# Eight-core trunk kernel: another order for the first twelve products, and column products of 64 tokens in the recurrence's chunks

## The edit

The diff does four things. The constants move from GpSimd's queue into the main queue behind unit 1, unit 2 is loaded before the second half of x and unit 3 behind it, and the second half comes in four parts instead of two. ScalarE and VectorE split all blocks of the first half of x before anything else of unit 1 and 2, and square them afterwards; GpSimd sums four blocks of the squares and VectorE the other four, and TensorE takes the sums and the spread of the inverse rms inside the blocks of unit 2, not between units. The token shift becomes a multiply on ScalarE (previous token times mu) and one operation on VectorE (token times 1 - mu, added), with eviction and shift parted by the split of unit u + 2; the preparation of chunk 0 starts one unit earlier, and the start of its inverse moves ahead of unit 11. In the chunks, the products with 128 output rows that form the state's input (`TIT`), the value sums (`nt`) and the key norms become two products of 64 output rows each, twice as many.

```diff
@@ -454,7 +456,7 @@
                 for i in range(units):
                     part_product(t, u + i, a + i, both, n, blocks, ready)
 
-        def half_unit_product(t, u, half):
+        def half_unit_product(t, u, half, between=()):
             slot, a = plan[u][1], u
             t.wait_ge(w_lo, splits_upto(u))
             if a >= 4:
@@ -466,7 +468,11 @@
                 for ww, part in ((WH, 0), (WH, 1), (WL, 0)):
                     m = nc.tensor.matmul(PS[:, acc_bank(a), :], ww[slot][:, w], H[half][:, k, part],
                                          start=k == 0 and ww is WH and part == 0, stop=k == KD - 1 and ww is WL)
-            m.then_inc(unit_done, 1)
+                if k == KD - 1:
+                    m.then_inc(unit_done, 1)
+                for block, product in between:
+                    if block == k:
+                        product()
 
         def copy_lo(act, u, a, n, dst):
 
@@ -507,27 +513,46 @@
             dve.wait_ge(x_rt, half + 1)
             nc.vector.reciprocal(XN[:, half], XN[:, half]).then_inc(x_rn, 1)
 
+        def x_squares_act(act, half, blocks):
+            for k in blocks:
+                nc.scalar.activation(XQ[:, k], XW[half][:, k], ACT.Square).then_inc(x_sq0, 1)
+
         def x_pool(pool):
 
             ch, TT = pool_ch, nc.gpsimd.tensor_tensor
             total = XQ[:, 0]
             for half in two:
-                if half:
-                    pool.wait_ge(x_ss, 1)
-                else:
-                    pool.wait_ge(x_lo, 3)
-                for k in range(1, KD):
+                pool.wait_ge(x_sq0, KD * half + 1)
+                for k in range(1, KD // 2):
                     pool.wait_ge(x_sq0, KD * half + k + 1)
                     ch.step(TT(total, total, XQ[:, k], ALU.add))
                     ch.wait()
                 pool.sem_inc(x_sq, 1)
 
+        def x_upper_dve(dve, half):
+
+            ch, TT = dve_ch, nc.vector.tensor_tensor
+            total = XQ[:, KD // 2]
+            for k in range(KD // 2 + 1, KD):
+                dve.wait_ge(x_sq0, KD * half + k + 1)
+                ch.step(TT(total, total, XQ[:, k], ALU.add))
+                ch.wait()
+            dve.sem_inc(x_up, 1)
+
         def x_sums_pe(t, half):
 
             t.wait_ge(x_sq, half + 1)
+            t.wait_ge(x_up, half + 1)
             for b in range(4):
-                m = nc.tensor.matmul(PS[:, 4, b:b + 1], XQ[:, 0, b * P:b * P + P], ones[:, 0:1], start=True, stop=True)
+                for k in (0, KD // 2):
+                    m = nc.tensor.matmul(PS[:, 4, b:b + 1], XQ[:, k, b * P:b * P + P], ones[:, 0:1], start=k == 0,
+                                         stop=k > 0)
             m.then_inc(x_ss, 1)
+
+        def first_sums_pe(t):
+
+            t.wait_ge(con_in, 16)
+            x_sums_pe(t, 0)
 
         def x_inverse_pe(t, half):
 
@@ -546,23 +571,39 @@
         def pre_mu(m):
             return V_MU + 4 + m
 
+        def pre_parts(u):
+
+            half, m = u // N_PRE, PRE_ORDER[u % N_PRE]
+            return half, m, ST[u % 2], pre_dst(m, half)
+
         def pre_dve(dve, ch, u):
 
-            half, m = u // N_PRE, PRE_ORDER[u % N_PRE]
-            st, dst = ST[u % 2], pre_dst(m, half)
+            half, m, st, _ = pre_parts(u)
             dve.wait_ge(unit_done, u + 1)
             dve.wait_ge(x_ri, half + 1)
-            nc.vector.tensor_tensor(st[:, 1:HALF + 1], PS[:, acc_bank(u), :],
-                                    RI[:, half * HALF:half * HALF + HALF], ALU.mult).then_inc(evicted, 1)
+            if u > 1:
+                dve.wait_ge(pre_done, u - 1)
+            ch.wait()
             if half:
                 ch.step(nc.vector.tensor_copy(st[:, 0:1], EDGE[:, m:m + 1]))
                 ch.wait()
+            nc.vector.tensor_tensor(st[:, 1:HALF + 1], PS[:, acc_bank(u), :],
+                                    RI[:, half * HALF:half * HALF + HALF], ALU.mult).then_inc(evicted, 1)
+
+        def pre_shift_act(act, u):
+
+            half, m, st, dst = pre_parts(u)
+            act.wait_ge(evicted, u + 1)
+            nc.scalar.activation(dst, st[:, 0:HALF], ACT.Copy, scale=VT[:, pre_mu(m):pre_mu(m) + 1]).then_inc(mu_part, 1)
+
+        def pre_shift_dve(dve, ch, u):
+
+            half, m, st, dst = pre_parts(u)
+            dve.wait_ge(mu_part, u + 1)
             dve.wait_ge(evicted, u + 1)
             if not half:
                 ch.step(nc.vector.tensor_copy(EDGE[:, m:m + 1], st[:, HALF:HALF + 1]))
-            ch.step(nc.vector.tensor_tensor(dst, st[:, 0:HALF], st[:, 1:HALF + 1], ALU.subtract))
-            ch.wait()
-            nc.vector.scalar_tensor_tensor(dst, dst, VT[:, pre_mu(m):pre_mu(m) + 1], st[:, 1:HALF + 1], ALU.mult,
+            nc.vector.scalar_tensor_tensor(dst, st[:, 1:HALF + 1], VT[:, V_OM + m:V_OM + m + 1], dst, ALU.mult,
                                            ALU.add).then_inc(pre_done, 1)
 
         def tanh_act(act, half):
...
@@ -769,7 +810,10 @@
         def key_norms_pe(t, e):
             prep_act.wait(t, e, "sq")
             for p in range(4):
-                m = nc.tensor.matmul(PS[:, B_PREP, 2 * p:2 * p + 2], T6[:, p], blk[:, 0:P:RH], start=True, stop=True)
+                for part in two:
+                    rows = half_rows(part)
+                    m = nc.tensor.matmul(PS[rows, B_PREP, 2 * p:2 * p + 2], T6[:, p, rows], blk[:, 0:P:RH],
+                                         start=True, stop=True)
             prep_pe.done(m, e, "n2")
 
         def inverse_norms_pe(t, e):
...
@@ -946,31 +1015,19 @@
 
             def value_sums(heads):
                 for h in heads:
-                    m = MM(PS[:, B_Z, RH * h:RH * h + RH], nt(h), TOK[:, 2, RH * h:RH * h + RH],
-                           start=False, stop=True, skip_group_check=True)
+                    for rows in (top, low):
+                        m = MM(PS[rows, B_Z, RH * h:RH * h + RH], nt(h)[:, rows], TOK[:, 2, RH * h:RH * h + RH],
+                               start=False, stop=True, skip_group_check=True)
                 return m
 
-            def start_inverse(m, pairs):
-
-                for p in pairs:
-                    for q in range(4):
-                        for par in two:
-                            rows, cols = half_rows(par), quarter(q)
-                            last = MM(block_bank((B_T, B_Y)[par], 32)[cols, p], ARBK[rows, m % 2, B_, p, cols],
-                                      ARBK[rows, m % 2, A_, p, cols], start=True, stop=True)
-                return last
-
-            top, low = half_rows(0), half_rows(1)
-            if n == 0:
-                prep_dve.wait(t, n, "b_dec")
-                lev_pe.done(start_inverse(n, range(4)), n, "diag")
             dense_pe(t, n, 0)
             if state:
                 inv_act.wait(t, c, "full")
                 inv_dve.wait(t, c, "tt5")
                 for h in range(8):
-                    m = MM(PS[:, B_M[1], RH * h:RH * h + RH], TIT[:, h], ZZ[:, RH * h:RH * h + RH],
-                           start=True, stop=True)
+                    for rows in (top, low):
+                        m = MM(PS[rows, B_M[1], RH * h:RH * h + RH], TIT[:, h, rows], ZZ[:, RH * h:RH * h + RH],
...
@@ -2084,14 +2132,16 @@
             sp.dma_start(VT[:, 0:V_ROWS], vectors).then_inc(vec_in, 16)
             load_unit(sp, 0)
             for half in two:
-                blocks = KD // len(x_in[half])
                 for q, arrived in enumerate(x_in[half]):
-                    part = slice(blocks * q, blocks * q + blocks)
+                    part = slice(2 * q, 2 * q + 2)
                     sp.dma_start(XW[half][:, part], xw[:, part, half * HALF:half * HALF + HALF]).then_inc(arrived, 16)
                 if half == 0:
                     load_unit(sp, 1)
+                    sp.dma_start(CON[:, :], consts).then_inc(con_in, 16)
+                    load_unit(sp, 2)
+            load_unit(sp, 3)
             sp.dma_start(LOR[:, :], lora).then_inc(lora_in, 16)
-            for u in range(2, FIRST["own"]):
+            for u in range(4, FIRST["own"]):
                 load_unit(sp, u)
                 if u == IN_BODIES + 1:
                     load_own_x(sp)
@@ -2109,7 +2159,6 @@
 
         @block.gpsimd
         def _(pool):
-            pool.dma_start(CON[:, :], consts).then_inc(con_in, 16)
             nc.gpsimd.memset(VT[:, V_EPS:V_EPS + 1], EPS).then_inc(zeros, 1)
             nc.gpsimd.memset(VT[:, V_LEPS:V_LEPS + 1], LNX_EPS).then_inc(zeros, 1)
             nc.gpsimd.memset(ST[0][:, 0:1], 0.0).then_inc(zeros, 1)
...
@@ -2129,37 +2178,44 @@
         def _(act):
             sp = Splits(lambda u: split_hi(act, u))
             act.wait_ge(vec_in, 16)
+            act.wait_ge(zeros, 1)
+            nc.scalar.copy(XN[:, 1, 0:1], VT[:, V_EPS:V_EPS + 1])
             sp.upto(0)
             for k in range(KD):
                 x_hi_act(act, 0, k)
-                nc.scalar.activation(XQ[:, k], XW[0][:, k], ACT.Square).then_inc(x_sq0, 1)
```

(138 more changed lines are left out.)

## What the kernel has to compute

```python
def conv_rwkv_mixer(h, w_in, conv_w, shift_mu, ...):
    proj = h @ w_in                      # h = rms_norm(x, norm_mix)
    pa, pb = proj[..., :A_COLS], proj[..., A_COLS:]
    ...
    pb_prev = jnp.pad(pb, ((0, 0), (1, 0), (0, 0)))[:, :-1]
    pb = pb + (pb_prev - pb) * shift_mu  # token shift
    r, k, v, w_lr, a_lr, g_lr = jnp.split(pb, ...)
    w = -jax.nn.softplus(-(w0 + jnp.tanh(w_lr) @ w_decay2)) - 0.5
    decay = jnp.exp(-jnp.exp(w))
    a = jax.nn.sigmoid(a0 + a_lr @ w_aaa2)
    kk = hs(k * k_k)
    kk = kk / jnp.maximum(jnp.linalg.norm(kk, axis=-1, keepdims=True), 1e-12)
    k = k * (1.0 + (a - 1.0) * k_a)
    out = rwkv7_scan(r_h, hs(decay), k_h, v_h, -kk, kk * a_h)
    ...
```

## Baseline

| | value |
|---|---|
| time, median of 3 runs (lowest, highest) | 773.76 us (770.78, 802.03) |
| the profiled execution's own time | 776.95 us |
| its span on the slowest core (core 2) | 775.4 us |
| busy share TensorE / VectorE / ScalarE / GpSimd | 91% / 68% / 52% / 22% |
| chain that ended last: TensorE / VectorE / issue / ScalarE | 73% / 14% / 7% / 4% |
| 0 to 20 us: TensorE busy, granted clock, DMA rate | 5.78 us, 1.00, 233 GB/s |
| 20 to 40 us | 15.53 us, 0.83, 176 GB/s |
| 40 to 60 us | 16.46 us, 0.92, 61 GB/s |
| 60 to 80 us | 17.46 us, 0.76, 97 GB/s |
| 80 to 100 us | 20.00 us, 0.99, 55 GB/s |
| 100 to 120 us | 14.68 us, 0.87, 78 GB/s |
| 180 to 240 us | 58.09 us, 1.00, 64 GB/s |

### One profiled run, no edit

One profiled execution on the slowest core, in us unless ns is written; L12 is line 12 of the kernel. 1 busy time (PEld: TensorE's weight loads), 2 busy tenths in 40 slices (PEclk: granted clock), 3 DMA queues, 4 the chain that ended last, 5 costly groups with the idle time before them and its releaser, 6 DMA issues.

```text
span 775.4 us, 23968 instructions; the slowest of 8 cores (760.7 to 775.4 us)
## 1 busy us (share of the span) xinstructions
PE 705.0 (91%) x9498; PEld 608.4 (78%) x9498; DVE 527.1 (68%) x828; ACT 406.2 (52%) x745; POOL 171.7 (22%) x186
## 2 busy tenths in 40 slices
PE   2788988999999999989998899999999876899998
PEld 1567867777788879877786799999999873577886
DVE  3568495767656563767535489887677783589996
ACT  4253343544443543444134368776555665688874
POOL 2422002161321200313305033221000533012200
PEclk9897998999999996999998699999999995799999
DMA  8512203101032110111112458777877792499993
GB/s 233 189 56 82 81 29 99 46 15 57 4 111 58 57 59 29 59 57 31 57 30 69 167 172 254 228 232 206 254 225 221 220 326 84 122 298 315 337 316 104
DMA packets 32493, 108.40 MB, mean 140 GB/s; under 512 B 3424, under 2 KB 5728, under 8 KB 32384
## 3 DMA queue, kind: packets, MB, share of 16 engines
q1 hardware_dynamic: 32176, 105.99, 44.1%
q0 software_dynamic: 208, 0.88, 0.4%
HBM read 106.24 MB, written 0.52 MB: 138 GB/s over the span
## 4 chain that ended last, share of the span: by engine, by line
PE 73%; DVE 14%; issue 7%; ACT 4%; DMA 1%; DVEq 1%; POOL 0%; SPq 0%; ACTq 0%; POOLq 0%
PE ps L429 14%; PE ps L1927 12%; PE ps L431 6%; PE ps L630 6%; PE ps L905 5%; PE ps L627 4%; PE ps L467 4%; DVE w_lo L402 3%; PE ps L949 2%; PE ps L445 2%; PE ps L944 2%; DMA x_first_half<-xw 1%; PE ps L791 1%; PE ps L1131 1%; PE ps L1064 1%
## 5 line engine op out<-in xcount | busy, mean ns | idle before, releaser
L402 DVE TENSOR_TENSOR w_lo<-w_raw,w_hi 128x1024 fp32r<-128x1024 f32 x172 | 213.5, 1253 | 71.7 <-ACT w_hi L397 68.2
L397 ACT CAST w_hi<-w_raw 128x1024 fp32r<-128x1024 f32 x172 | 179.9, 1049 | 84.6 <-PE ps L467 31.4
L429 PE MATMUL ps<-h,w_hi 128*128 128x384 f32 (+1 forms) x296 | 83.5, 359 | 0.0
L429 PE MATMUL ps<-hidden,w_hi 128*128 128x384 f32 x256 | 74.3, 364 | 0.0
L431 PE MATMUL ps<-h,w_lo 128*128 128x192 f32 (+1 forms) x296 | 72.6, 245 | 0.0
L467 PE MATMUL ps<-h_first_half,w_hi 128*128 128x512 f32 x144 | 52.3, 448 | 22.2 <-DVE h_first_half L503 18.6
L630 PE MATMUL ps<-own_x,w_own 128*128 128x196 f32 x272 | 60.8, 351 | 4.1 <-DVE own_t L604 3.0
L431 PE MATMUL ps<-hidden,w_lo 128*128 128x192 f32 x256 | 64.4, 252 | 0.0
L431 PEld LDWEIGHTS ps<-h,w_lo 128*128 128x128 f32 x296 | 56.6, 191 | 0.0
L429 PEld LDWEIGHTS ps<-h,w_hi 128*128 128x128 f32 x296 | 55.6, 188 | 0.1
L467 PEld LDWEIGHTS ps<-h_first_half,w_hi 128*128 128x128 f32 x144 | 30.6, 220 | 31.4 <-issue 25.2
(11 more groups left out here) (322 smaller groups left out, 1571.5 us busy)
## 6 DMA issues: line engine op xcount, KB each, us to landing
w_raw<-weights SPq DMA_DIRECT2D x172, 512.0 KB, 5.9
w_own<-weights SPq DMA_DIRECT2D x17, 512.0 KB, 3.8
x_first_half<-xw SPq DMA_DIRECT2D x4, 512.0 KB, 11.3
x_second_half<-xw SPq DMA_DIRECT2D x2, 1024.0 KB, 18.6
own_x<-xw SPq DMA_DIRECT2D x2, 392.0 KB, 3.6
constants<-consts POOLq DMA_DIRECT2D x1, 768.0 KB, 9.4
residual<-xw SPq DMA_DIRECT2D x1, 768.0 KB, 5.3
lora_w<-lora SPq DMA_DIRECT2D x1, 512.0 KB, 20.7
```

What stands on the lines that cost most here:

```text
L397: nc.scalar.copy(WH[slot][:, :], WR[raw][:, :]).then_inc(w_hi, 1)
L402: nc.vector.tensor_tensor(WL[slot][:, :], WR[raw][:, :], WH[slot][:, :].bitcast(F32), ALU.subtract).then_inc(w_lo, 1)
L429: nc.tensor.matmul(pair, WH[slot][:, w], both(k), start=first and k == 0, stop=False, skip_group_check=True)
```

## A guess before measuring

TensorE, with 73% of the chain that ended last, was taken as the bound; about 22 us from the first units and 12 us from the chunks, 34 us off 773.8, gave about 740 us, range 726 to 757.

## On the chip

Change in run time: -1.2%.

The changed kernel took 763.76 us (median of 10 runs, 761.00 to 769.43) against 773.21 us: a ratio of 0.9876 (95% interval 0.985 to 0.9902), 1.2% faster. The forecast was 740 us. The profiled execution took 766.11 us, with a span of 764.6 us on its slowest core (core 4).

What follows compares the result with a forecast made beforehand.

Steps and rivals of the forecast that it cites:

- the first units: Start, before the first body's inverse: unit 1 starts near 19 us instead of 27.06, units bound by TensorE; gain about 22 us.
- the halved products: Chunks: state's input, value sums and key norms as products writing 64 rows; 12 us counted as gain.
- The price of a half product: Chunks: sixteen products writing 64 rows take 1.08 us; the three groups save 2.07 us per chunk, 16.6 us over eight.
- The rival: Chunks: a half product costs as much as a whole, adding 38 us against 22 us won: 790 us; slower by over 2%: 0.02.
- 12 of the 16.6 us: Chunks: some of the 16.6 us saving is given back where VectorE holds the chain; 12 us counted.
- Later stages move forward as they are: Stages after the changed ones: they only start earlier, with no gain or loss counted for them.

## Afterwards

### Why the prediction was wrong

The forecast was 740 us, 22 us from the first units and 12 us from the halved products. The kernel took 763.8 us, 1.2% less than before. The main cause: the halved products won nothing that can be measured. Their saving in TensorE's work was returned as waits for VectorE, as waits for code that their doubled number of instructions brings, and as time at the low clock. And the first units, which moved the start of the bodies by most of the forecast 22 us, lost 6.3 us of that again in the bodies. With the new first units alone, whole products left in the chunks, the kernel stands at 0.9888 of the time before (0.9834 to 0.9942), as far down as with everything (0.9876); with the halved products alone it stands at 1.0026 (0.9979 to 1.0073).

1. **The first units: the mechanism right, the gain too large.** The sum put unit 1 at 19 us and a gain of 22 us at the start of the bodies. Unit 1 starts at 19.58 us, and the first level of the first body moved by 19.4 us (116.8 to 97.4 us, mean of eight cores). Some 1 us of that is likely the halved key norms of the first two chunks: with the old first units and halved products the level came 1.0 us earlier, too. In the kernel before 8 us lay between unit 11 and that level, 5.3 of them waits for VectorE (core 2); now the level follows at once.

2. **The price of a half product: right in the main.** The forecast read from other products of that shape that 16 products of 64 output rows cost 1.08 us, and counted 16.6 us of saving over eight chunks. The value sums of four heads fell from 1.03 to 0.62 us, and TensorE's work in the bodies, counted at full clock, by 10.7 us with the old first units (281.1 to 270.4 us) and by 12.1 us with the new ones (282.5 to 270.4). The three groups of products alone fell by 14.1 us in the bodies (36.2 to 22.1), and others, the dense ones above all, took some 2 us more. The rival, that a half costs as much as a whole and 38 us come on top, did not happen. Without the lower half, the upper one took as long as both together: the pair runs side by side. The Trainium skill, "TensorE: Matmul & The Clock Gate", section "Why this matters for your kernels", says that products whose outputs lie in different column groups run concurrently; the trace agrees, with 0.61 us for the upper halves alone and 0.62 us for both.

3. **That 12 of the 16.6 us would reach the end: the step that failed.** The forecast took TensorE's share of the chain (73%) for a licence to subtract work, and allowed 4.6 us for waits on VectorE alone. Waits for VectorE did grow by about that: by 4.1 us with the new first units (11.3 to 15.4), by 6.5 with the old (8.6 to 15.1). What it put at nothing is the rest. With the new first units 12.1 us of work became those waits, 2.9 us more idle time that no engine's work ends, and 13.9 us more at the low clock, which cost half their length, 7.0 us. With the old ones 10.7 us of work became the waits, 2.7 us of such idle time and 4.5 us at the low clock, worth 2.3 us. Nothing was left, in either case.

4. **Where it went: VectorE, code and the clock.** Halving doubles the number of these products: 9834 matmul records instead of 9514 with whole products and the same first units. Idle time that no engine's work ends is 10.0 us per core in the bodies of the changed kernel, 7.1 with whole products, 5.0 in the kernel before. It lies on a grid of one gap in about 125 matmul records, and when 62 records were put ahead of the program, the gaps stayed on that grid and so fell at other products. In the changed kernel 74 of 75 such gaps over 0.25 us end 2.2 to 2.9 us after a packet of code began to move. So TensorE waits there for its code. Behind a gap of about 1.4 us in body 4 the granted clock fell to 1.2 GHz for 8 to 18 us on all eight cores, and the body took 40.3 us against 34.9 with whole products; with the gap moved into body 5, body 4 took 34.8 us and body 5 bore the low clock. The weightiest evidence is the kernel that issues only one of the two halves for the state's input and the value sums (an incomplete result): the same work (270.0 against 270.4 us) and the same waits for VectorE (16.4 against 15.9 us) with 256 matmul records fewer. On the same chip it took 754.58 us against 768.38, and its bodies 303.8 us against 311.6: 4.0 us less of idle time without an end by another engine, and 8.1 us less at the low clock. So the doubled instructions cost some 8 us in the bodies. VectorE's chain before the next inverse waits with a weight split in it, and moving that split took 2.3 us off bodies 0 and 1 together, less than the noise of the time.

5. **"Later stages move forward as they are": wrong by 6 us.** The first units alone lengthen the bodies from 305.3 to 311.6 us, most of it in body 0 (4.1 us). There TensorE now arrives before VectorE's last eviction (0.8 us) and ScalarE's table load (0.7 us), and at a border of code (2.5 us). In body 6, 0.9 us more idle time at a border of code and 3.8 us more at the low clock, at half their length, account for the other 2.7 us.

What stays open is how much of the low time is due to code gaps alone. In a second profile of the changed kernel two of eight cores have the gap in body 4 (1.7 and 1.2 us) and no low clock there; the clock also fell in bodies without such a gap (in body 4 of two of eight cores of the kernel before). Open, too, is how much the place of the gaps counts beside their number: with the 62 records put ahead, and every half issued, the kernel took 756.85 us (0.9749 of the time before, 0.9664 to 0.9834), only 2.0 us more than with upper halves only on that chip, where the changed kernel was not run.

### What to carry to other kernels

Work taken off the engine that holds the chain is only a gain if the engine has something to do next: ask of each cut what it does to the instruction count, to the idle time behind it and to the clock, and read those three from the trace before summing. In a stretch of products that take some 15 to 40 ns each (0.68 us for 50 of a level, 0.62 us for 16 halves), count instructions as a cost of their own; cutting a product in two there can cost as much as the array wins. A start-up stage that is made faster hands its leftovers to the next stage, so look at what the other engines still owe when it ends.

### What the runs showed of the hardware

TensorE's code arrives in packets of 16 KB, about 125 matmul records with their weight loads, and at a border of such blocks TensorE stood still for up to 3.9 us in the profile of the changed kernel, in dense stretches of small products. It went on 2.2 to 2.9 us after the packet began to move, in 74 of 75 gaps over 0.25 us. The same gap had different lengths on different cores (at the 700th record 1.1 us on core 2, 2.9 us on core 4 and 3.9 us on core 7). The Trainium skill, "Runtime: NRT & Kernel Launch", section "Instruction fetch mechanics", says that code is refilled in blocks of 16 KiB, 256 instructions, and that the cost of crossing a border is mostly hidden; the traces agree on the block, but in these bodies it is not hidden, with 5.0 to 10.4 us per core, from the kernel before to the changed one, of idle time that no engine's work ends.
